# Up projections of a two-layer decoder trunk: 30 of 32 outputs in pairs by Strassen's product

## What was changed

The 30 up outputs after the opening are made in 15 pairs per layer. A pair takes two weight blocks as a 2 x 2 arrangement (output x input half) and `hs` as a 2 x 2 arrangement (input half x token half), and forms the four quarter results from seven products instead of eight, in the Winograd form of Strassen's scheme. A product is 4 matmuls of 128x128 by 288, into a PSUM bank of its own (7 of 8 banks). VectorE makes the sums of weights (`weight_sums`, four per pair, one of them in place in the ring) and once per layer the sums of tokens (`token_sums`), merges the products into `U` (`up_pairs`, five additions per pair) and applies ReLU and `rstd` to two outputs at once (`scale_pair`). ScalarE copies the first product out and squares. The scratch for this lies in the key/value ring's area, so layer 1's first pages are asked for after the first down block. The reduction for the next norm becomes three additions (`sum_squares`), in the tail of a layer behind the first pair. TensorE makes the statistics after the second pair, and waits for the last merge before the down projection. Down, output and input projections stay as they are.

```diff
+UP_PAIRS = (N_UP - 2) // 2
+P1, P2, P6, P3, P4, P5, P7 = range(7)
...
-O_DN0 = O_UP0 + N_UP
+O_DN0 = O_UP0 + 2
...
+        TC0 = FB0 + KD * T
+        tc = area(TC0, 16 * TH).rearrange("p (n k t) -> p n k t", n=4, k=4)
+        SC0 = TC0 + 16 * TH
+        sc = area(SC0, 3072).rearrange("p (u n k m) -> p u n k m", u=2, n=3, k=4)
+        part_a, part_b = area(SC0 + 3072, TH), area(SC0 + 3072 + TH, TH)
+        part_c = area(SC0 + 3072 + 2 * TH, 2 * TH).rearrange("p (n t) -> p n t", n=2)
...
+        ps_all = ctx.enter_context(nc.psum_tensor("ps", [P, 4096], F32))
+        ps = [ps_all[:, i * 1024:(i + 1) * 1024] for i in range(4)]
+        banks = ps_all[:].rearrange("p (b x) -> p b x", b=8)[:, :, 0:TH]
...
+        SCALED_AT = [(), (), (0, 1)] + [(j - 1,) for j in range(3, UP_PAIRS)]
...
 (SyncE)
             load_layer0(sp, (0, 2))
+            sp.wait_ge(w_used, G_DN0 + 1)
             load_batch(sp, (0, 2), 0, 0, USES0)
 (GpSimd)
-            stream(G_OUT0, G_OUT0 + RING)
+            stream(G_OUT0, G_DN0 + RING + 1)
             load_batch(pool, (1, 3), 0, 0, USES0)
-            stream(G_OUT0 + RING, G_OUT1 + RING)
+            stream(G_DN0 + RING + 1, G_OUT1 + RING)
...
 (TensorE)
+            def product(bank, w, x):
+                for k in range(4):
+                    mm = pe.matmul(bank, w[:, k], x[:, k], start=(k == 0), stop=(k == 3))
+                return mm
+
+            def pair(layer, n, g, o):
+                s0, s1 = g % RING, (g + 1) % RING
+                first = n % UP_PAIRS == 0
+                pe.wait_ge(w_landed[s0], 16 * (g // RING + 1))
+                if first:
+                    pe.wait_ge(dense_out, o + 1)
+                if n:
+                    pe.wait_ge(kept_1, n)
+                product(banks[:, P1], wring[:, s0, 0:4], quad(hs, 0, 0)).then_inc(prod, 1)
+                pe.wait_ge(w_sums, 4 * n + 1)
+                if first:
+                    pe.wait_ge(h_sums, 4 * layer + 1)
+                if n:
+                    pe.wait_ge(merged, 5 * n - 1)
+                product(banks[:, P5], sc[:, n % 2, 0], tc[:, 0]).then_inc(prod, 1)
+                pe.wait_ge(w_sums, 4 * n + 2)
+                if first:
+                    pe.wait_ge(dense_out, o + 2)
+                    pe.wait_ge(h_sums, 4 * layer + 3)
+                product(banks[:, P6], sc[:, n % 2, 1], tc[:, 1]).then_inc(prod, 1)
+                pe.wait_ge(w_sums, 4 * n + 3)
+                if n % UP_PAIRS == 2:
+                    pe.wait_ge(rstd_ready, 2 * layer + 2)
+                product(banks[:, P7], wring[:, s1, 0:4], tc[:, 2]).then_inc(prod, 1)
+                product(banks[:, P2], wring[:, s0, 4:8], quad(hs, 1, 0)).then_inc(prod, 1)
+                if first:
+                    pe.wait_ge(h_sums, 4 * layer + 4)
+                product(banks[:, P4], wring[:, s1, 4:8], tc[:, 3]).then_inc(prod, 1)
+                pe.wait_ge(w_sums, 4 * n + 4)
+                if n:
+                    pe.wait_ge(merged, 5 * n)
+                for k in range(4):
+                    mm = pe.matmul(banks[:, P3], sc[:, n % 2, 2, k], hs[:, 4 + k, TH:T], start=(k == 0), stop=(k == 3))
+                    if k == 0:
+                        mm.then_inc(w_used, 2)
+                mm.then_inc(prod, 1)
...
-                dense(g_up + 2, o_up + 2, N_UP - 2, hs, peel=2, after=up_stats)
+                for j in range(UP_PAIRS):
+                    pair(layer, layer * UP_PAIRS + j, g_up + 2 + 2 * j, o_up)
+                    if j == 1:
+                        pe.wait_ge(merged, 5 * (layer * UP_PAIRS + j) + 2)
+                        norm_stats(2 * layer + 1)
+                pe.wait_ge(merged, 5 * UP_PAIRS * (layer + 1))
                 closing(2 * layer + 1, g_dn, o_dn, U, sub=4, u0=N_UP * layer)
 (ScalarE, in up_outputs: after copying the opening's two outputs)
+                for j in range(UP_PAIRS):
+                    n = layer * UP_PAIRS + j
+                    act.wait_ge(prod, 7 * n + 1)
+                    if n:
+                        act.wait_ge(merged, 5 * n - 2)
+                    act.activation(part_a, banks[:, P1], ACT.Copy).then_inc(kept_1, 1)
+                    if j == 2:
+                        rstd_of(2 * layer + 1)
+                    for m in SCALED_AT[j]:
+                        if m >= 1:
+                            squared_pair(m - 1)
+                for m in range(UP_PAIRS - 2, UP_PAIRS + 1):
+                    squared_pair(m)
...
 (VectorE)
-                if c < 3:
-                    dve.wait_ge(sqx_ready, 2 * KD * (c + 1))
-                    dve.tensor_reduce(acc, fb.rearrange("p c t -> p t c"), AX.X, ALU.add).then_inc(acc_ready, 1)
+            def sum_squares(c):
+                dve.wait_ge(sqx_ready, 2 * KD * (c + 1))
+                dve.tensor_tensor(fb[:, 0:4], fb[:, 0:4], fb[:, 4:8], ALU.add)
+                dve.drain()
+                dve.tensor_tensor(fb[:, 0:2], fb[:, 0:2], fb[:, 2:4], ALU.add)
+                dve.drain()
+                dve.tensor_tensor(acc, fb[:, 0], fb[:, 1], ALU.add).then_inc(acc_ready, 1)
...
+            def weight_sums(n, g):
...
+                dve.tensor_tensor(s_1, a21, a22, ALU.add).then_inc(w_sums, 1)
+                dve.drain()
+                dve.tensor_tensor(s_2, s_1, a11, ALU.subtract).then_inc(w_sums, 1)
+                dve.tensor_tensor(a21, a11, a21, ALU.subtract).then_inc(w_sums, 1)
+                dve.drain()
+                dve.tensor_tensor(s_4, a12, s_2, ALU.subtract).then_inc(w_sums, 1)
...
+            def token_sums(layer):
...
+                dve.wait_ge(h_ready, h0 + KD + 4)
+                dve.tensor_tensor(tc[:, 0], b12, b11, ALU.subtract).then_inc(h_sums, 1)
+                dve.wait_ge(h_ready, h0 + 2 * KD)
+                dve.tensor_tensor(tc[:, 2], b22, b12, ALU.subtract).then_inc(h_sums, 1)
+                dve.drain()
+                dve.tensor_tensor(tc[:, 1], tc[:, 2], b11, ALU.add).then_inc(h_sums, 1)
+                dve.drain()
+                dve.tensor_tensor(tc[:, 3], b21, tc[:, 1], ALU.subtract).then_inc(h_sums, 1)
...
+                u = U[:, 2 * m:2 * m + 2]
+                dve.scalar_tensor_tensor(u, u, 0.0, rstd[:, 0:T].unsqueeze(1).broadcast_to([P, 2, T]), ALU.max, ALU.mult).then_inc(scaled, 1)
+
+            def up_pairs(layer, g0, o0):
+                for j in range(UP_PAIRS):
+                    n = layer * UP_PAIRS + j
+                    out = U[:, 2 * j + 2:2 * j + 4]
+                    dve.wait_ge(kept_1, n + 1)
+                    dve.wait_ge(prod, 7 * n + 3)
+                    dve.tensor_tensor(part_b, part_a, banks[:, P6], ALU.add).then_inc(merged, 1)
+                    dve.drain()
+                    dve.wait_ge(prod, 7 * n + 4)
+                    dve.tensor_tensor(part_c, part_b.unsqueeze(1).broadcast_to([P, 2, TH]), banks[:, P5:P7 + 1], ALU.add).then_inc(merged, 1)
+                    if j + 1 < UP_PAIRS:
+                        weight_sums(n + 1, g0 + 2 * j + 4)
+                    dve.drain()
+                    dve.wait_ge(prod, 7 * n + 5)
+                    dve.tensor_tensor(out[:, 0, 0:TH], part_a, banks[:, P2], ALU.add).then_inc(merged, 1)
+                    for m in SCALED_AT[j]:
+                        scale_pair(layer, o0, m)
+                    dve.wait_ge(prod, 7 * n + 6)
+                    dve.tensor_tensor(two(out[:, 1]), part_c[:, 1:2].broadcast_to([P, 2, TH]), banks[:, P4:P5 + 1], ALU.add).then_inc(merged, 1)
+                    dve.wait_ge(prod, 7 * n + 7)
+                    dve.tensor_tensor(out[:, 0, TH:T], part_c[:, 0], banks[:, P3], ALU.add).then_inc(merged, 1)
+                    dve.drain()
+                    if j == 0:
+                        sum_squares(2 * layer)
...
 (tail on VectorE)
                 closing(2 * layer)
-                square(layer, o_up)
+                weight_sums(layer * UP_PAIRS, g_up + 2)
+                token_sums(layer)
+                up_pairs(layer, g_up, o_up)
                 closing(2 * layer + 1)
+                if layer == 0:
+                    sum_squares(1)
```

More of the change, by code:

```diff
@@ L65 @@
 O_UP1 = O_OUT1 + N_OUT
-O_DN1 = O_UP1 + N_UP
+O_DN1 = O_UP1 + 2
 CONST = [("ones", 128), ("ident", 128), ("rot", 128), ("zeros", 128), ("cos", T), ("sin", T),
@@ L341, in trunk, with quad @@
         OPENED = [2 * c for c in range(4)]
+        def quad(ap, k, h):
+            return ap[:, 4 * k:4 * k + 4, h * TH:(h + 1) * TH]
         def thalf(ap, h):
@@ L1146, in closing, with up_outputs, squared_pair @@
                     squared(1)
+            def up_outputs(layer, g0, o0):
+                for j in range(2):
+                    act.wait_ge(w_used, g0 + j + 1)
+                    act.activation(two(U[:, j]), halves(ps[(o0 + j) % 2]), ACT.Copy).then_inc(dense_out, 1)
+                def squared_pair(m):
+                    act.wait_ge(scaled, layer * (UP_PAIRS + 1) + m + 1)
+                    act.activation(U[:, 2 * m:2 * m + 2], U[:, 2 * m:2 * m + 2], ACT.Square).then_inc(relu_sq, 2)
```

(30 more changed lines are left out.)

11 lines of the change are left out of this document (5 added, 6 removed).

## The program it belongs to

```
def sq_relu_mlp(h, w_up, w_down):
    u = jax.nn.relu(h @ w_up)
    return (u * u) @ w_down
...
    x = x + rms_norm(mix, p['norm_mix_post'][layer])
    f = sq_relu_mlp(rms_norm(x, p['norm_ffn_pre'][layer]), p['w_up'][layer], p['w_down'][layer])
    x = x + rms_norm(f, p['norm_ffn_post'][layer])
```

## The kernel as it stood

| What | us |
|---|---|
| Median of 3 runs | 2071.26 |
| Lowest and highest of them | 2065.96, 2080.22 |
| Span of the profiled execution | 2076.1 |
| TensorE busy (share) | 1928.1 (93%) |
| VectorE busy | 759.0 (37%) |
| ScalarE busy | 436.1 (21%) |
| GpSimd busy | 267.6 (13%) |

### One profiled run, no edit

How to read it: one execution, slowest core, us unless ns; L and a number is a source line. 1 busy time by engine, 2 the same in 40 slices (tenths; PEclk the granted TensorE clock), 3 DMA queues, 4 the chain that set the end, 5 groups by cost and what they waited for, 6 DMA issues and landing times.

```text
span 2076.1 us, 32206 instructions
## 1 busy us (share of the span) xinstructions
PE 1928.1 (93%) x11246; PEld 1396.9 (67%) x11246; DVE 759.0 (37%) x1683; ACT 436.1 (21%) x844; POOL 267.6 (13%) x482
## 2 busy tenths in 40 slices
PE   7899979888699999999999998888899999999997
PEld 5477435555576777777777773555576777777775
DVE  3489876687205211200002422777415112200003
ACT  1301044567113000000002200444413000000000
POOL 3003112222200000000000000343100000000000
PEclk9999989999799999999999999999999999999999
DMA  5421176889712222222223121999422222222222
GB/s 173 145 76 31 43 293 220 312 315 324 272 61 61 69 62 71 71 61 71 71 62 102 60 61 48 326 374 380 147 64 69 62 70 71 63 69 71 66 65 66
DMA packets 96705, 264.65 MB, mean 127 GB/s; under 512 B 13713, under 2 KB 22162, under 8 KB 95954
## 3 DMA queue, kind: packets, MB, share of 16 engines
q0 software_dynamic: 46560, 167.80, 24.1%
q1 hardware_dynamic: 45746, 88.83, 12.2%
q10 hardware_dynamic: 4288, 6.51, 0.9%
HBM read 255.27 MB, written 7.82 MB: 127 GB/s over the span
## 4 chain that ended last, share of the span: by engine, by line
PE 71%; DVE 12%; DMA 4%; issue 3%; ACT 3%; DVEq 2%; ACTq 2%; SPq 1%; POOLq 0%; POOL 0%
PE ps L517 52%; PE ps L532 5%; DVE arena L1645 5%; DMA arena<-in_kv_c 3%; PE ps L616 2%; DMA arena<-in_kv_ab 1%; PE ps L810 1%; DVE arena L1504 1%; PE ps L973 1%; ACTq L354 1%; PE ps L600 1%; PE ps L755 1%; PE ps L853 1%; DVEq L1508 1%; SPq L369 1%
## 5 line engine op out<-in xcount | busy, mean ns | idle before, releaser
L517 PE MATMUL ps<-hs,wring 128*128 128x288 f32 x3200 | 785.1, 408 | 5.8 <-DVE hs L1473 2.6
L517 PEld LDWEIGHTS ps<-hs,wring 128*128 128x128 f32 x3200 | 610.6, 191 | 176.6 <-issue 7.1
L517 PE MATMUL ps<-arena,wring 128*128 128x288 f32 x1792 | 434.9, 406 | 0.0
L517 PEld LDWEIGHTS ps<-arena,wring 128*128 128x128 f32 x1792 | 340.5, 190 | 94.1
L440 POOL DMA_DIRECT2D wring<-in_weights x170 | 90.2, 531 | 1278.4 <-PE ps L517 1160.8
L1548 DVE TENSOR_TENSOR arena<-arena,norm 128x576 f32 x64 | 48.5, 758 | 358.6 <-ACT arena L1152 349.7
L1484 DVE TENSOR_TENSOR norm<-norm 128x576 f32<-128x576 f32 x22 | 16.7, 758 | 434.6 <-ACT norm L1113 434.6
L1152 ACT ACTIVATE arena<-ps 128x576 f32<-128x576 f32 x76 | 49.4, 650 | 513.1 <-PE ps L517 508.5
L1113 ACT ACTIVATE norm<-ps 128x576 f32<-128x576 f32 x26 | 16.9, 651 | 528.5 <-PE ps L517 528.5
L369 POOL DMA_DIRECT2D arena<-in_kv_ab x128 | 68.7, 537 | 261.4 <-PE ps L810 133.8
L1645 DVE TENSOR_SCALAR_CACHE_REDUCE arena<-arena,isel 128x1088 f32<-128x1088 f32 (+1 forms) x124 | 91.3, 793 | 4.9 <-issue 2.6
(11 more groups left out here) (267 smaller groups left out, 1836.8 us busy)
## 6 DMA issues: line engine op xcount, KB each, us to landing
wring<-in_weights POOLq DMA_DIRECT2D x174, 512.0 KB, 3.8
arena<-in_kv_ab SPq DMA_DIRECT2D x128, 320.0 KB, 5.5
arena<-in_kv_ab POOLq DMA_DIRECT2D x128, 320.0 KB, 6.5
arena<-in_kv_c SPq DMA_DIRECT2D x128, 256.0 KB, 4.9
arena<-in_kv_c POOLq DMA_DIRECT2D x128, 256.0 KB, 5.5
arena<-in_w_v_ab SPq DMA_DIRECT2D x1, 2560.0 KB, 10.5
xs<-in_x_t SPq DMA_DIRECT2D x4, 576.0 KB, 6.6
out_y_t<-xs SPq DMA_DIRECT2D x8, 288.0 KB, 2.2
```

Of the source, the lines that this page charges most:

```text
L517: mm = pe.matmul(out[:, h * 512:h * 512 + TH], wring[:, slot, k], inp[:, b * KD + k, h * TH:(h + 1) * TH], start=(b == 0 and k == 0), stop ...
```

## Timing with the edit

Faster: a run takes 2.8% less time than it did.

The changed kernel takes 2016.21 us (median of 4 runs, 2014.38 to 2022.20) where the kernel before takes 2075.74 (4 runs on the same chip). The ratio is 0.9719, with a 95% interval from 0.9695 to 0.9742: 58 us less, between 54 and 63. The forecast was 2015 us, a saving of 56 from the 2071.26 that was the median of before when it was made; the fourth run moved that median to 2075.74. The profiled execution ran 2016.29 us with a span of 2014.6, so about 1.7 us lie around the span.

What follows compares the result with a forecast made beforehand. TensorE alone bounds the up/down stages, so matmul count is time: 29.1 - 0.9 - 0.1 = 28.1 us saved per layer, 56 us in all, taking the 2071.26 median to 2015 us; range 2006 to 2033.

Steps and rivals of the forecast that it cites:

- Matmuls: Up stage: 28 matmuls per pair instead of 32, 60 fewer per layer at 0.485 us, 29.1 us per layer, 58.2 in all.
- Waits and straight code: Up pairs: satisfied waits and unrolled code cost 0; other end 0.2 us per product, 42 us over 210 products.
- The rival of seams: Products in the up stage are not seamless: 0 to 42 us lost, say 21 us, giving 2036; chance 0.08.
- VectorE's chain: Between P7 and the next pair's P5, VectorE needs 6.24 of 7.5 us; slack 1.26 us, no steady wait.
- Pair 2 with its two scalings: Pair 2 scales twice, so VectorE needs 7.57 us against 7.5: a TensorE wait of some 0.1 us.
- The rival in which the change loses: VectorE's chain before P5 takes 10.9 us, 3.4 us wait in 28 pairs, 2110 us; turns at 9.5; chance 0.03.
- The sum of squares, the start of the stage, ScalarE: Three additions (4.9 us), opening weight and token sums, and ScalarE's 1.6 of 13.58 us per pair: no TensorE wait.
- End of the stage: TensorE stands until the last merge before the down projection: 0.9 us per layer, between 0.6 and 1.2.
- The forecast's own window for the stage: Up stage from first pair to first down matmul: 15 x 13.58 + 0.97 + 0.9 = 205.6 us instead of 233.8.
- The clock: Stop at each up stage's end: no clock fall counted; the rival that it falls costs 3.4 us, 2018, chance 0.08.
- Weights: Both blocks of a pair requested together, needed 10.1 us later, landing in at most 9.2 us: cost 0.
- Pages: Layer 1's first pages requested after down block 1 instead of earlier: 0, between 0 and a gain of 2.7 us.

Runs made afterwards that it cites:

- the eighth product: Changed kernel with P2 computed a second time in every pair, read by nobody, giving 32 matmuls again: 2075.81 us against 2077.22 for the kernel before, ratio 0.9999.
- 0.67 us more: Changed kernel with one useless VectorE addition of 576 columns ahead of every pair's fourth merge: 2019.64 us, layer 0's stage 205.8 us.
- with 1.87 us added: Changed kernel with a useless VectorE addition of 1728 columns ahead of every pair's fourth merge: 2032.13 us, layer 0's stage 213.3 us.
- with 3.9: Changed kernel with two useless 1728-column VectorE additions and a drain ahead of every pair's fourth merge: 2113.87 us, ratio 1.020 to the kernel before.
- one of 4.4 us: Changed kernel with two useless 1728-column additions and a drain before the last merge of each up stage: 2028.92 us (one run).
- The two direct comparisons: Kernel before with only layer 1's first page requests moved after the first down block: 2074.81 against 2077.22 us (0.9987), then 2071.03 against 2075.11 (0.9979).
- the six indirect ones: Comparisons with the kernel before, less what traces explain: changed kernel (0.9719, 0.9715, 0.9729), with eight products (0.9999), with down projection started before the last merge (0.9699, 0.9733).

## Afterwards

### Why the prediction was right

**The total.** 56 us were forecast. The up and down stages gave 56.6, the whole kernel 58.3 (54 to 63). That the time itself, 2016.21, came within 1.2 us of 2015 is partly luck: it was counted from a median of before that lay 4.5 us below that of the result, and 56 us off 2075.74 would have been 2019.5. The start that was 4.5 us low and the saving that was 3 us short, by these medians, nearly cancelled.

**Matmuls.** 60 fewer per layer at 0.485 us, 29.1 us: confirmed by the stage, and by the eighth product, which takes all of it back.

**Waits and straight code.** Taken at 0, with 0.2 us per product as the other end: 0. In the stage of 205.22 us, 15 pairs of 13.58, 0.97 of statistics and the stop of 0.55 are all there is. The rival of seams falls.

**VectorE's chain.** 6.21 us against 6.24, item by item from the rows of before: 0.76 and 0.67 for merges, 0.69 for weight sums, 1.35 for 1152 columns with two operations (forecast 1.41, from a row of 1281 ns for 1024 columns; the forecast's own line of 158 ns and 1.04 per column gives 1.36). The forecast's terms for a whole pair add up to 7.0 or 7.1 us rather than the 7.2 it wrote, which changes nothing. Broadcast operands and a sum over two PSUM banks cost nothing extra. Pair 2 with its two scalings was forecast at a wait of 0.1; it had none, and 0.67 us more made it wait, as it should with the slack all but used up. The rival in which the change loses was put at a chain of 9.5 us. The runs enclose it: with 1.87 us added (8.1 in all) the kernel is still 1.9% faster than before, with 3.9 (10.1 in all) 2% slower, and there the lower clock adds to the waits.

**The sum of squares, the start of the stage, ScalarE:** no wait for any of them; the three additions took 2.56, 1.36 and 0.76 us (forecast 2.55, 1.36, 0.76).

**End of the stage.** Taken at 0.9 us, between 0.6 and 1.2: 0.82 in full, of which the trace shows 0.55 as the wait and 0.27 as a longer piece behind it. The terms inside it are not those of the forecast. The last merge started 0.04 us after TensorE's last matmul by the chain (850.83 + 1.94 = 852.77, then 852.81), where 0.2 was taken, and the first matmul 0.06 us after the merge's end. Why the piece behind is 0.27 us longer is not shown. With the 0.1 us of pair 2 that did not come, a layer gained 28.28 us where 28.1 were forecast. The forecast's own window for the stage, 205.6 us, held 205.22, since the 0.27 lie outside it.

**The clock.** No fall at a stop of 0.55 us, as forecast: it stayed 1.00 on both sides, in all three profiles of the changed kernel. The Trainium skill ("TensorE: Matmul & The Clock Gate", "Loop structure matters more than you think") says that VectorE copying a result out of PSUM does not break the array's warmth, with the next matmuls following immediately. The trace agrees: VectorE read PSUM through the whole up stage, and TensorE ran on at 1.00. But the rule speaks of matmuls that go on meanwhile. It puts no price on a stop in which TensorE waits for VectorE, so the forecast's reading, that by it the price would be 0 at 1174 us too, went further than the page. What such stops cost, the runs show: one of 0.55 us nothing in clock, those of 2.33 us sometimes 1.7 us, that of 2.44 us 1.7, one of 4.4 us 2.7 in both layers. Reckoning by length alone, as the forecast did ("a third as long"), was right for 0.55 us and would not have been for stops of 2 to 4 us. All of these stops were for VectorE; none for another cause was tried.

**Weights.** From request to landing in the up stage (648 to 853 us), then in the down stage with the pages in it (853 to 1071 us):

```profile
DMA to landing us min/median/max: 3.5/4.1/5.9
```

```profile
DMA to landing us min/median/max: 3.4/3.6/7.6
```

At most 5.9 us against a cover of 10.1, with two blocks asked for at once; no wait for weights anywhere in the tails.

**Pages.** Taken at 0, between 0 and a gain of 2.7 us. The two direct comparisons say 2.7 and 4.4 us (0.13% and 0.21%), the six indirect ones -2.8 to 4.3, so the value taken was probably low; whether the upper bound was too is open. It is the one term of the sum that the runs may put elsewhere. With some 2 us for it, the total is 58 to 59, inside the measured 54 to 63. The forecast of 56 lies inside as well, so the total can't tell the two apart.

### What to carry to other kernels

Where one engine is the bound and its price per instruction is fixed, count its instructions: seven products for eight saved exactly the eighth, less 0.8 us for the one stop per layer that was new. What has to be checked is not how busy the helping engine is but the one stretch in which its results are awaited, added up by starts and not by durations. Here 1.3 us of it were left at half load, and 3.9 us more turned a gain of 2.8% into a loss of 2%.

### What the runs showed of the hardware that was not expected

- VectorE's operations cost the same with a broadcast operand or two PSUM banks in one access pattern: 576 columns 0.75 us in the merges, 757 ns before.
- Regular waits of 2.33 us of TensorE for VectorE, one in 16 to 18 us, brought its granted clock down after six of eleven and not after five (0.72 and 1.00 as means of 6 and 4 us). A wait of 3.60 us did and one of 3.61 us did not. In layer 0 the slower matmuls added about a third to the waits alone (12.7 us on 36.1).
- After a stop of 0.55 us at a clock of 1.00 the next 448 matmuls still took 0.27 us more than without a stop (217.55 and 217.28 us).
- A stop of 4.4 us was followed by four microseconds at a clock of 0.50 (854 to 858 us in layer 0) and cost 2.7 us of slower matmuls, in both layers.
- Kernels that are alike up to there reached the same place of the program up to 8 us earlier or later (530.9 to 539.3 us), through the paged attention stages; two profiles of one kernel lay 6.2 us apart (530.92 and 537.11). Profiles can't be compared across those stages more closely than that.
